# A kernel of four attention mixers: TensorE multiplies a matrix of ones into spare PSUM banks in its gaps

## The chip, the core and the metric

The kernel runs on one core of a Trainium2 chip. The metric is the time of one execution on the device in microseconds (us); the median of several executions is compared. Five engines work side by side, each on an instruction stream of its own, and meet only through semaphores: TensorE (PE in the profile), VectorE (DVE), ScalarE (ACT), GpSimd (POOL) and SyncE (SP), which here issues DMA transfers. The profile also shows the clock that was granted to TensorE, as a share of full speed; it has two levels, 1.2 and 2.4 GHz, shown as 0.50 and 1.00.

## The reference

A sequence of 1024 tokens with 1024 features goes through two blocks of two mixers each. All arithmetic is in fp32.

```python
def first_block(x, ...):
    y = gla_mixer(x, gla_w_in, gla_w_a2, gla_b_a2, gla_norm_g, gla_w_out)
    x = layer_norm(DEEPNORM_ALPHA * x + y, ln_g[0], ln_b[0])
    k_sh, v_sh = shared_kv(x, w_kv)
    y = dilated_mixer(x, swa_w_in, swa_w_out, k_sh, v_sh)
    return layer_norm(DEEPNORM_ALPHA * x + y, ln_g[1], ln_b[1])

def second_block(x, c, positions, ...):
    for i in range(2):
        shift, scale, gate = modulation(c, ada_w[i], ada_b[i])
        h = rmsnorm(x, norm_g[i]) * (1.0 + scale) + shift
        y = diff_attention(h, ...) if i == 0 else mla(h, ...)
        x = x + gate * y
    return rmsnorm(x, final_norm_g)
```

`gla_mixer` is gated linear attention (4 heads, chunks of 64), `dilated_mixer` is causal sliding-window attention in three groups of dilation 1, 4 and 16 (8 query heads, 2 key and value heads), whose three results are weighted by a softmax of their log-sum-exps. `diff_attention` has 8 heads with two softmax maps each, `mla` has 8 heads with low-rank queries, keys and values. Each mixer begins with a wide projection and ends with an output projection of 1024 by 1024.

## The kernel before, in words

The program is a row of phases, each written by hand for all five engines: `gate_phase`, `gla_phase`, `out_phase(0)`, the sliding-window phase (SWA), `out_phase(1)`, the differential attention phase (DA), `out_phase(2)`, the two phases of MLA, and `out_phase(3)`. A phase is one block: its engines start together and meet at a barrier at its end. Activations lie transposed, features in 8 tiles of 128 partitions (`k` counts them), tokens along the free axis in two halves of 512.

**Projections.** A product of fp32 matrices is made of three matmuls in the type fp32r: each operand is split into a rounded part (`hi`) and a rest (`lo`), and hi·hi, lo·hi and hi·lo are added up in one PSUM bank. For every `k`, half and slot of the weights that gives three matmuls of 128 x 512, for instance lines L199 to L201, L828 to L830, L1306 to L1308 or L1407 to L1409. SP loads the weights slot by slot (512 KB), POOL splits them (L108 and L110, semaphore `w_ready`). The activations are split by ACT (`x_hi`) and DVE (`x_lo`). PE waits for `w_ready` and for the `lo` part of each tile.

**`gate_phase`** (from L140). POOL sets the tile `ones` (128 x 128, fp32) with a memset at L179 and splits the first two slots. PE makes 48 matmuls in slot 0 (L199 to L201). ACT and DVE split their result (`a_hi`, `a_lo`, L225), and PE goes on with the gate's second projection (L132 to L134).

**`out_phase(idx)`** (L724). PE runs `unit(half, slot)` for 2 x 8 units (L828 to L830). Some of their products were made in the phase before: `EARLY` (L721) says up to which `k`, so that in `out_phase(1)` and `out_phase(2)` the first half lacks only `k` = 7 when the phase begins, in `out_phase(0)` `k` = 5 to 7, in `out_phase(3)` all. The units rotate over PSUM banks and wait for `evac`, which DVE signals when it has added a bank to the residual (L988). Then come the sums over features for the norm: `first_sum` and `second_sum` multiply `ones` by a tile of sums (L845). Between and after them `next_slot(half, ...)` makes the first projections of the next phase, again at L828 to L830; it waits for `lo2_ready`, which DVE signals tile by tile as it subtracts (L1040, line L976 for the first split of a phase). `out_phase(1)` ends one block of the model and begins the next (`both` in the code), so it has two norms in a row, and a sum of squares at L884. `out_phase(3)` is the end of the program (`final`).

**SWA.** PE's stream for a head is: scores with pieces of the next head's projections in between (`fill`, L1306 to L1308), a transpose of the log-sum-exps (L1419), more pieces, a transpose of the softmax totals once a DMA has brought them (wait for `total_in`, L1426), then the transposes of the probabilities (`turn_p`, L1377) and the weighted sums. In the last head there is no next head: PE makes the early part of the output projection instead, `out_products(k)` for `k` = 0 and 1 ahead of L1426 and `k` = 2 to 4 behind it (L1407 to L1409).

```python
                else:
                    out_products(0)
                    out_products(1)
                pe.wait_ge(m.total_in, h * 48 + 48)
                nc.tensor.transpose(turn(1)[:, 0:96], ...).then_inc(m.bt_done, 1)   # L1426
```

**DA.** Its last instructions on PE are `out_products(6)` and `square_sum(7, 1)`, which multiplies `ones` by the squares of the last head's output (L1851). After them the last feature tile of the attention output is normalised by DVE and ACT, and `out_phase(2)` splits it.

Of the kernel before, what the change touches and what calls it, by code (L numbers as in the profile page):

```python
# [27 lines left out]
P = 128  # L28
# [108 lines left out]
    return mm  # L137

def vec(g, name, j=0):  # L140
    return g.vecs[:, VEC[name] + j:VEC[name] + j + 1]

# [7 lines left out]
def gate_phase(nc, g):  # L150

    s0 = FIRST["gate"]
    with ExitStack() as ctx:
        a_hi = ctx.enter_context(nc.sbuf_tensor("a_hi", [P, 1, S], F32R))
        a_lo = ctx.enter_context(nc.sbuf_tensor("a_lo", [P, 1, S], F32R))
        x_in = [nc.alloc_semaphore(f"x_in{i}") for i in range(4)]
        m = semaphores(nc, "gate_", "const_in x_hi_ready x_lo_ready a_hi_ready a_lo_ready".split())
        block = ctx.enter_context(nc.Block())

        @block.sync
        def _(sp):
            for i in range(4):
                sp.dma_start(g.o_t[:, 2 * i:2 * i + 2, :], g.x_t[2 * i:2 * i + 2].rearrange("k p s -> p k s"))\
                    .then_inc(x_in[i], 16)
                if i < 2:
                    sp.dma_start(g.w_raw[:, i, :], g.w_slots[i]).then_inc(g.raw_full[i], 16)
            sp.dma_start(g.vecs[:, :], g.vecs_in).then_inc(m.const_in, 16)
            sp.dma_start(g.ident[:, :], g.ident_in).then_inc(m.const_in, 16)
            for u in range(2):  # L170
                sp.wait_ge(g.raw_free, u + 1)
                sp.dma_start(g.w_raw[:, u, :], g.w_slots[2 + u]).then_inc(g.raw_full[u], 16)
            sp.wait_ge(g.raw_free, s0 + 3)
            sp.dma_start(g.w_raw[:, 0, :], g.w_slots[s0 + 4]).then_inc(g.raw_full[0], 16)
            sp.wait_ge(m.const_in, 32)

        @block.gpsimd
        def _(pool):
            nc.gpsimd.memset(g.ones[:, :], 1.0)  # L179
            for u in range(2):  # L180
                pool.wait_ge(g.raw_full[u], 16)
                pool.sem_inc(g.split_begun, 1)
                nc.gpsimd.tensor_scalar(g.w_hi[:, u, :], g.w_raw[:, u, :], 1.0, 0.0, ALU.mult, ALU.add)
                pool.drain()
                nc.gpsimd.tensor_tensor(g.w_lo[:, u, :], g.w_raw[:, u, :], g.w_hi[:, u, :], ALU.subtract)\
                    .then_inc(g.w_ready, 1)
                pool.drain()
                pool.sem_inc(g.raw_free, 1)
            split_slot(nc, pool, g, s0 + 2, 0)

        @block.tensor
        def _(pe):
            pe.wait_ge(g.w_ready, s0 + 1)
            for k in range(KT):
                pe.wait_ge(m.x_lo_ready, k + 1)
                w = slice(k * P, (k + 1) * P)
                for half in range(2):
                    dst, cols = g.pj[:, 0, half * HALF:(half + 1) * HALF], slice(half * HALF, (half + 1) * HALF)
                    nc.tensor.matmul(dst, g.w_hi[:, 0, w], g.x_hi[:, k, cols], start=(k == 0), stop=False)  # L199
                    nc.tensor.matmul(dst, g.w_hi[:, 0, w], g.x_lo[:, k, cols], start=False, stop=False)  # L200
                    mm = nc.tensor.matmul(dst, g.w_lo[:, 0, w], g.x_hi[:, k, cols], start=False, stop=(k == KT - 1))  # L201
            mm.then_inc(g.slot_done, 1)
            pe.wait_ge(g.w_ready, s0 + 2)
            pe.wait_ge(m.a_lo_ready, 1)
            for h in range(GLA_HEADS):
                for half in range(2):
                    cols = slice(half * HALF, (half + 1) * HALF)
                    mm = project_half(nc, g, gate_banks(g, h)[:, cols], 1, half, a_hi, a_lo, range(1), first_block=h)
            mm.then_inc(g.slot_done, 1)

        @block.scalar
        def _(act):
            for k in range(KT):
                act.wait_ge(x_in[k // 2], 16)
                nc.scalar.copy(g.x_hi[:, k, :], g.o_t[:, k, :]).then_inc(m.x_hi_ready, 1)
            act.wait_ge(g.slot_done, s0 + 1)
            nc.scalar.copy(a_hi[:, 0, :], g.pj[:, 0, :]).then_inc(m.a_hi_ready, 1)

        @block.vector
        def _(dve):  # L220
            for k in range(KT):
                dve.wait_ge(m.x_hi_ready, k + 1)
                nc.vector.tensor_tensor(g.x_lo[:, k, :], g.o_t[:, k, :], g.x_hi[:, k, :], ALU.subtract).then_inc(m.x_lo_ready, 1)
            dve.wait_ge(m.a_hi_ready, 1)
            nc.vector.tensor_tensor(a_lo[:, 0, :], g.pj[:, 0, :], a_hi[:, 0, :], ALU.subtract).then_inc(m.a_lo_ready, 1)  # L225
# [498 lines left out]
def out_phase(nc, g, idx):  # L724
# [7 lines left out]
    with ExitStack() as ctx:  # L732
# [22 lines left out]
        LAST_IN_BANK = [max((j for j in range(n) if BANK[j] == BANK[n]), default=None) for n in range(2 * KT)]  # L755
        w_of = lambda k: (g.w_hi[:, k, :], g.w_lo[:, k, :]) if k < 2 else (own_hi[:, k - 2, :], own_lo[:, k - 2, :])
        UNITS = 2 * KT
        PASS_ONE = {10: (0, 1), 11: (2, 3), 12: (4, 5), 13: (6, 7)}
        PASS_TWO = {11: (0, 1), 12: (2, 3), 13: (4, 5), 14: (6, 7)}

# [64 lines left out]
        def _(pe):  # L825
# [6 lines left out]
            def unit(half, slot):  # L832
                n = half * KT + slot
                if half == 0:
                    pe.wait_ge(g.w_ready, s0 + slot + 1)
                if LAST_IN_BANK[n] is not None:
                    pe.wait_ge(m.evac, LAST_IN_BANK[n] + 1)
                for k in range(first if (half, slot) in begun else 0, KT):
                    if slot == 0 and k >= first:
                        pe.wait_ge(m.split, split_of(half, k))  # L840
                    mm = products(pj_bank(BANK[n]), *w_of(slot), half, k)
                mm.then_inc(g.slot_done if half else m.unit_done, 1)
# [28 lines left out]
            for slot in range(KT):  # L871
                unit(1, slot)
                if slot == 1:
                    first_sum(0)
                    second_sum(0)
            if both:
                pe.wait_ge(m.acc3_ready, 1)
                column_sums(acc[:, 0, :], bank(1)).then_inc(m.ss2_done, 1)
                first_sum(1)
                second_sum(1)  # L880
                next_slot(0, range(KT), (0, 1))
                for k in range(KT):
                    pe.wait_ge(m.sq2_ready, KT + k + 1)
                    mm = nc.tensor.matmul(bank(3), g.ones[:, :], sq2[:, k % 2, :], start=(k == 0), stop=(k == KT - 1))  # L884
                    mm.then_inc(m.sq2_used if k < KT - 1 else m.ss2_done, 1)
                next_slot(1, range(KT), (0, 1))
            elif final:
                second_sum(1)
            else:
                next_slot(0, range(4))  # L890
                first_sum(1)
                next_slot(0, range(4, 6))
                second_sum(1)
                next_slot(0, range(6, KT))
                if center:
                    next_slot(0, range(KT), (1,))
                next_slot(1, range(KT), (0, 1) if center else (0,))

        @block.scalar
# [241 lines left out]
def swa_phase(nc, g):  # L1141
# [19 lines left out]
    with ExitStack() as ctx:  # L1161
# [14 lines left out]
        m = semaphores(nc, "swa_", names)  # L1176
# [118 lines left out]
        def _(pe):  # L1295
# [26 lines left out]
            def alone(kv):  # L1322
                pending = None
                before = "k"
                if kv == 0:
                    pe.sem_inc(m.half_done, 2)
                for kind, j, slot, nz in standalone(kv):
                    free = []
                    if slot > 1:
# [14 lines left out]
            def head(kv, hh, h, nxt):  # L1344
# [54 lines left out]
                def out_products(k):  # L1399

                    if k == 0:
                        pe.wait_ge(g.w_ready, s0 + SLOTS["swa"] + 2)
                        pe.wait_ge(m.j_dve, (z + 1 - G * (kv + 1)) * 2)
                    pe.wait_ge(m.o_lo_ready, k + 1)
                    w = slice(k * P, (k + 1) * P)
                    for slot in range(2):
                        nc.tensor.matmul(proj(slot), g.w_hi[:, slot, w], g.x_hi[:, k, cols[0]], start=(k == 0), stop=False)  # L1407
                        nc.tensor.matmul(proj(slot), g.w_hi[:, slot, w], g.x_lo[:, k, cols[0]], start=False, stop=False)
                        nc.tensor.matmul(proj(slot), g.w_lo[:, slot, w], g.x_hi[:, k, cols[0]], start=False, stop=False)  # L1409
# [12 lines left out]
                else:  # L1422
                    out_products(0)
                    out_products(1)
                pe.wait_ge(m.total_in, h * 48 + 48)
                nc.tensor.transpose(turn(1)[:, 0:96], back[0:96, :], g.ident[0:96, 0:96]).then_inc(m.bt_done, 1)  # L1426
                if nxt:
# [259 lines left out]
def da_phase(nc, g):  # L1687
# [7 lines left out]
    with ExitStack() as ctx:  # L1695
# [89 lines left out]
        def _(pe):  # L1785
# [139 lines left out]
            heads(pe, head)  # L1925
            out_products(HEADS - 2)
            square_sum(HEADS - 1, 1)

        @block.scalar
        def _(act):  # L1930
# [886 lines left out]
```

## Time and profile before

| | |
|---|---|
| time, median of 3 executions | 2870.19 us (2868.14 to 2872.62) |
| profiled execution, its own time | 2870.51 us |
| its span (first to last instruction) | 2868.7 us |
| mean granted TensorE clock | 0.983 |
| PE busy | 2729.3 us (95%), 14046 records |
| DVE busy | 1561.8 us (54%) |
| ACT busy | 1182.8 us (41%) |
| POOL busy | 1020.0 us (36%) |
| DMA | 161.24 MB, mean 56 GB/s |

The profile's times are those of one execution; a busy PE counts matmuls at whichever clock they ran, so a stretch at clock 0.50 is busy for twice as long with the same work. Idle time in front of an instruction is shown with what ended it, in the form [idle <-engine and tile].

### The profile page before, as it was taken

What the parts mean: (1) busy time and instruction counts of PE and PEld (TensorE: products, weight loads), DVE (VectorE), ACT (ScalarE), POOL (GpSimd) and SP (SyncE); (2) the same over time, 40 slices, a digit from 0 to 9 for tenths busy, and PEclk for the clock granted to TensorE, in tenths of its full rate; (3) what the DMA queues carried; (4) which work ended last, traced back from release to release, by engine and by line L of the source; (5) the groups of instructions that cost most, each with busy time, mean ns of one, the idle gap of its engine ahead of it and who ended that gap; (6) DMA issues with size and microseconds to landing.
All of it is one profiled execution on the core that took longest, in us unless ns stands there. A gap on an engine that the chain in (4) does not pass through costs nothing. (4 is left out here: it accounts for less than half of the span.)

```text
span 2868.7 us, 37297 instructions
## 1 busy us (share of the span) xinstructions
PE 2729.3 (95%) x14046; PEld 2215.5 (77%) x14046; DVE 1561.8 (54%) x2005; ACT 1182.8 (41%) x2011; POOL 1020.0 (36%) x550
## 2 busy tenths in 40 slices
PE   7999999989999999979899999999889999999988
PEld 6887887778888888867577777777677777888866
DVE  6765665724555055556765655665734326555553
ACT  4233133324444244443545555455623425444432
POOL 4553453154444554422143232433031342323240
PEclk9999999999999999989899999999999999999999
DMA  4223423211110111022111011111031110000021
GB/s 162 96 70 118 133 81 106 77 66 38 37 37 31 43 33 37 30 96 74 54 37 45 30 45 30 44 38 37 16 125 66 44 45 23 15 8 15 8 96 59
DMA packets 56920, 161.24 MB, mean 56 GB/s; under 512 B 8272, under 2 KB 9936, under 8 KB 56784
## 3 DMA queue, kind: packets, MB, share of 16 engines
q1 hardware_dynamic: 49584, 133.13, 14.0%
q10 hardware_dynamic: 7200, 26.22, 2.8%
q8 instruction: 96, 1.57, 0.2%
q14 instruction: 40, 0.33, 0.0%
HBM read 133.99 MB, written 17.99 MB: 53 GB/s over the span
## 5 line engine op out<-in xcount | busy, mean ns | idle before, releaser
L108 POOL TENSOR_SCALAR w_hi<-w_raw 128x1024 fp32r<-128x1024 f32 x124 | 135.8, 1095 | 971.7 <-PE pj L1801 362.2
L110 POOL TENSOR_TENSOR w_lo<-w_raw,w_hi 128x1024 fp32r<-128x1024 f32 x124 | 306.3, 2470 | 18.4 <-issue 5.0
L1306 PE MATMUL pj<-x_hi,w_hi 128*128 128x512 f32 x672 | 278.2, 414 | 7.6 <-POOL w_lo L110 4.1
L1308 PE MATMUL pj<-x_hi,w_lo 128*128 128x512 f32 x672 | 263.2, 392 | 0.0
L1307 PE MATMUL pj<-x_lo,w_hi 128*128 128x512 f32 x672 | 262.8, 391 | 0.0
L132 PE MATMUL pj<-x_hi,w_hi 128*128 128x512 f32 x544 | 218.7, 402 | 3.3 <-DVE gate_cumsum L576 3.0
L134 PE MATMUL pj<-x_hi,w_lo 128*128 128x512 f32 x544 | 212.6, 391 | 0.0
L133 PE MATMUL pj<-x_lo,w_hi 128*128 128x512 f32 x544 | 212.4, 390 | 0.0
L1799 PE MATMUL pj<-x_hi,w_hi 128*128 128x512 f32 x448 | 196.3, 438 | 0.0
L2078 DVE TENSOR_REDUCE da_neg_max<-at 128x1 f32<-128x1024 f32 x128 | 150.5, 1217 | 78.4 <-PE at L1827 78.2
L1801 PE MATMUL pj<-x_hi,w_lo 128*128 128x512 f32 x448 | 176.5, 394 | 0.0
L1800 PE MATMUL pj<-x_lo,w_hi 128*128 128x512 f32 x448 | 175.6, 392 | 0.0
L1571 DVE TENSOR_TENSOR swa_q<-pj,swa_cos 128x512 f32<-128x512 f32 x60 | 57.3, 960 | 191.1 <-PE pj L1308 190.7
L1306 PEld LDWEIGHTS pj<-x_hi,w_hi 128*128 128x128 f32 x672 | 126.8, 189 | 36.2 <-DVE o_t L1610 6.5
L828 PE MATMUL pj<-x_hi,out_w_hi 128*128 128x512 f32 x384 | 152.6, 397 | 0.1
L830 PE MATMUL pj<-x_hi,out_w_lo 128*128 128x512 f32 x384 | 150.3, 391 | 0.0
L829 PE MATMUL pj<-x_lo,out_w_hi 128*128 128x512 f32 x384 | 150.2, 391 | 0.0
L1308 PEld LDWEIGHTS pj<-x_hi,w_lo 128*128 128x128 f32 x672 | 126.4, 188 | 27.7
L1307 PEld LDWEIGHTS pj<-x_lo,w_hi 128*128 128x128 f32 x672 | 126.9, 189 | 23.8
L1968 ACT COPY da_p_t<-pj 128x512 f32<-128x512 f32 x128 | 74.9, 585 | 159.8 <-PE pj L1835 155.4
L910 ACT ACTIVATE out_squares<-o_t 128x512 f32<-128x512 f32 x64 | 40.4, 632 | 228.3 <-DVE o_t L997 114.2
L1845 PEld LDWEIGHTS pj<-da_p_t,da_v 128*128 128x128 f32 x1024 | 125.0, 194 | 11.4 <-ACT da_p_t L1968 6.6
(408 smaller groups left out, 6776.3 us busy)
## 6 DMA issues: line engine op xcount, KB each, us to landing
w_raw<-w_slots SPq DMA_DIRECT2D x158, 512.0 KB, 3.5
o_t<-ada_t ACTq DMA_DIRECT2D x24, 512.0 KB, 3.5
ada_row<-ada_t ACTq DMA_DIRECT2D x24, 512.0 KB, 3.5
x_res<-o_t SPq DMA_DIRECT2D x24, 512.0 KB, 2.8
o_t<-x_res SPq DMA_DIRECT2D x24, 512.0 KB, 6.1
da_swapped<-da_raw SPq DMA_DIRECT2D x56, 128.0 KB, 2.3
o_t<-x_t SPq DMA_DIRECT2D x4, 1024.0 KB, 9.1
o_t<-x_t SPq DMA_DIRECT2D x8, 512.0 KB, 5.6
```

The costliest lines, as they stand in the source:

```text
L110: nc.gpsimd.tensor_tensor(g.w_lo[:, u, :], g.w_raw[:, u, :], g.w_hi[:, u, :], ALU.subtract)\
L132: nc.tensor.matmul(dst, w_hi, x_hi[:, k, cols], start=(j == 0), stop=False)
L133: nc.tensor.matmul(dst, w_hi, x_lo[:, k, cols], start=False, stop=False)
L134: mm = nc.tensor.matmul(dst, w_lo, x_hi[:, k, cols], start=False, stop=(j == n - 1))
L828: nc.tensor.matmul(dst, w_hi[:, w], g.x_hi[:, k, cols[half]], start=(k == 0), stop=False)
L1306: nc.tensor.matmul(proj(half), g.w_hi[:, u, w], g.x_hi[:, k, cols[half]], start=(k == 0), stop=False)
L1307: nc.tensor.matmul(proj(half), g.w_hi[:, u, w], g.x_lo[:, k, cols[half]], start=False, stop=False)
L1308: mm = nc.tensor.matmul(proj(half), g.w_lo[:, u, w], g.x_hi[:, k, cols[half]], start=False, stop=(k == KT - 1))
L1799: nc.tensor.matmul(proj(half), g.w_hi[:, u, w], g.x_hi[:, k, cols[half]], start=(k == 0), stop=False)
L1800: nc.tensor.matmul(proj(half), g.w_hi[:, u, w], g.x_lo[:, k, cols[half]], start=False, stop=False)
L1801: mm = nc.tensor.matmul(proj(half), g.w_lo[:, u, w], g.x_hi[:, k, cols[half]], start=False, stop=(k == KT - 1))
L2078: nc.vector.tensor_reduce(nm[:, col:col + 1], map_banks(c), AX.X, ALU.max, negate=True).then_inc(m.nm_ready, 1)
```

## The change

A new helper `keep_busy` issues `n` fp32 matmuls of `ones` (128 x 128) by `ones` (128 x 128) into a PSUM bank that holds nothing at that time. It is called at 18 places in PE's streams, 456 matmuls in all; nothing reads their results. The memset of `ones` now signals a semaphore `ones_ready`, for which PE waits at the start of the program. At two places a wait for `evac` stands ahead of the new matmuls. No other instruction is added, removed or put in another order, and only PE's stream and that semaphore change.

```diff
+def keep_busy(nc, g, spare, n):
+
+    for _ in range(n):
+        nc.tensor.matmul(spare[:, 0:P], g.ones[:, :], g.ones[:, :], start=True, stop=True)
...
-            nc.gpsimd.memset(g.ones[:, :], 1.0)
+            nc.gpsimd.memset(g.ones[:, :], 1.0).then_inc(m.ones_ready, 1)
...
         @block.tensor
         def _(pe):
+            pe.wait_ge(m.ones_ready, 1)
+            keep_busy(nc, g, g.pj[:, 0, :], 72)
             pe.wait_ge(g.w_ready, s0 + 1)
...
             pe.wait_ge(g.w_ready, s0 + 2)
+            keep_busy(nc, g, g.at, 18)
             pe.wait_ge(m.a_lo_ready, 1)
...
+        IDLE = {0: {5: 8, 6: 12}, 1: {7: 16}, 2: {7: 14}, 3: {0: 14}}[idx]
...
                 for k in range(first if (half, slot) in begun else 0, KT):
+                    if n == 0 and k in IDLE:
+                        keep_busy(nc, g, bank(0), IDLE[k])
                     if slot == 0 and k >= first:
                         pe.wait_ge(m.split, split_of(half, k))
...
             if both:
+                keep_busy(nc, g, bank(2), 14)
                 pe.wait_ge(m.acc3_ready, 1)
                 column_sums(acc[:, 0, :], bank(1)).then_inc(m.ss2_done, 1)
+                keep_busy(nc, g, bank(2), 32)
                 first_sum(1)
                 second_sum(1)
+                pe.wait_ge(m.evac, UNITS)
+                keep_busy(nc, g, pj_bank(0), 24)
                 next_slot(0, range(KT), (0, 1))
+                keep_busy(nc, g, pj_bank(1), 10)
                 for k in range(KT):
                     pe.wait_ge(m.sq2_ready, KT + k + 1)
...
+                keep_busy(nc, g, pj_bank(1), 42)
                 next_slot(1, range(KT), (0, 1))
             elif final:
+                keep_busy(nc, g, bank(2), 14)
                 second_sum(1)
...
+                if not center:
+                    pe.wait_ge(m.evac, UNITS)
+                    keep_busy(nc, g, pj_bank(1), 28)
                 next_slot(1, range(KT), (0, 1) if center else (0,))
...
                 if kv == 0:
                     pe.sem_inc(m.half_done, 2)
+                    keep_busy(nc, g, g.at, 28)
...
                         pe.wait_ge(g.w_ready, s0 + SLOTS["swa"] + 2)
                         pe.wait_ge(m.j_dve, (z + 1 - G * (kv + 1)) * 2)
+                        keep_busy(nc, g, proj(0), 36)
                     pe.wait_ge(m.o_lo_ready, k + 1)
...
                     out_products(0)
                     out_products(1)
+                    keep_busy(nc, g, turn(1), 38)
                 pe.wait_ge(m.total_in, h * 48 + 48)
...
             square_sum(HEADS - 1, 1)
+            keep_busy(nc, g, map_banks(0), 36)
```

Line numbers of the changed kernel are shifted: the new matmuls stand at L143, what was L199 is L207, L828 is L838, L845 is L857, L1407 is L1431, L1426 is L1451, L1851 is L1876.

In the last head of SWA, PE's stream in the changed kernel is this (x36 and x38 are repetitions; the two transposes are those of the log-sum-exps and of the totals):

```order
L1443 MATMUL pj<-ident,swa_lse 96x128
L143 MATMUL pj<-ones 128x128 x36
L1431 MATMUL pj<-x_hi,w_hi 128x512
L1432 MATMUL pj<-x_lo,w_hi 128x512
L1433 MATMUL pj<-x_hi,w_lo 128x512
...
L143 MATMUL pj<-ones 128x128 x38
L1451 MATMUL pj<-ident,swa_total_t 128x96
L1431 MATMUL pj<-x_hi,w_hi 128x512
```

Before, the four triples of `out_products` followed the first transpose at once, and the second transpose followed them at once.

Between DA and `out_phase(2)` PE's stream in the changed kernel is this (the branch rows are the end of one block, where the engines meet, and the start of the next):

```order
L1876 MATMUL pj<-da_o_rstd,ones 128x512
L143 MATMUL at<-ones 128x128 x36
L1720 UNCONDITIONAL_BRANCH
L834 UNCONDITIONAL_BRANCH
L143 MATMUL at<-ones 128x128 x14
L838 MATMUL pj<-x_hi,w_hi 128x512
```

Before, nothing stood between `square_sum` (L1851) and the first matmul of `out_phase(2)` (L828) but the two branches.

## Rows read from the trace of the kernel before

**Rows 1.** Stretches and their sum: us, PE busy (x), PEclk, DMA share, GB/s.

```profile
28.20:31.61 3.41, 3.05 (x7) 0.50 0.21 40
...
594.81:598.23 3.42, 3.42 (x10) 0.50 0.42 143
...
1270.65:1277.48 6.83, 4.99 (x12) 0.50 0.80 282
...
2093.26:2100.09 6.83, 4.55 (x11) 0.50 0.76 255
...
sum 99.64, PE 67.63; mean PE 4.23
```

**Rows 2.** Groups, timeline (start us, us, ..., [idle before <-releaser]) and stretches: fp32 matmuls.

```profile
L845 PE MATMUL at<-out_sum,ones 128*128 128x512 f32 x26 | 15.0, 682 | 8.5 <-DVE out_sum L992 4.2 <-DVEq L1011 2.5 <-DVEq L1022 1.9
...
1801.86 1.95 PE L1845 MATMUL pj<-da_p_t,da_v 128*128 128x128 f32 x16
1803.56 0.48 PE L1799 MATMUL pj<-x_hi,w_hi 128*128 128x512 f32 x1
...
1197.60:1208.20 10.60, 10.60 (x98) 1.00 0.01 2
```

**Rows 3.** Timeline, start of out_phase(1), ACT and PE.

```profile
1270.64 1.15 ACT L903 ACTIVATE x_hi<-o_t 128x512 fp32r<-128x512 f32 x2 [4.52 <-PEq L1161]
...
1272.49 0.77 PE L828 MATMUL pj<-x_hi,w_hi 128*128 128x512 f32 x1 [3.47 <-DVE x_lo L976]
...
1276.46 0.63 PE L828 MATMUL pj<-x_hi,out_w_hi 128*128 128x512 f32 x1
...
1280.40 0.39 PE L828 MATMUL pj<-x_hi,out_w_hi 128*128 128x512 f32 x1
...
1281.08 0.39 PE L828 MATMUL pj<-x_hi,out_w_hi 128*128 128x512 f32 x1
```

**Rows 4.** Timeline, gate phase, POOL and PE.

```profile
0.75 0.20 POOL L179 MEMSET ones<- 128x128 f32 x1 [0.29 <-POOLq L2810]
...
12.28 0.80 PE L199 MATMUL pj<-x_hi,w_hi 128*128 128x512 f32 x1 [12.28 <-POOL w_lo L185]
...
28.56 0.77 PE L132 MATMUL pj<-a_hi,w_hi 128*128 128x512 f32 x1 [2.45 <-DVE a_lo L225]
```

**Rows 5.** Timeline, start of out_phase(0), DVE.

```profile
486.09 1.43 DVE L988 SCALAR_TENSOR_TENSOR o_t<-o_t,pj 128x512 f32<-128x512 f32 x2
```

**Rows 6.** Timeline, start of SWA, PE.

```profile
593.69 0.50 PE L1306 MATMUL pj<-x_hi,w_hi 128*128 128x512 f32 x1 [4.06 <-POOL w_lo L110]
```

**Rows 7.** Timeline, last head of SWA, DVE and PE.

```profile
1234.18 0.69 DVE L1610 SCALAR_TENSOR_TENSOR o_t<-o_t,pj 128x512 f32<-128x512 f32 x1 [2.61 <-ACT o_t L1504]
...
1236.49 0.77 PE L1407 MATMUL pj<-x_hi,w_hi 128*128 128x512 f32 x1 [4.55 <-DVE x_lo L1616]
...
1246.16 0.42 PE L1426 MATMUL pj<-ident,swa_total_t 96*128 96x96 f32 x1 [5.07 <-DMA swa_total_t<-swa_total_lse]
...
1252.31 0.93 PE L1377 MATMUL pj<-ident,swa_p 128*128 128x128 f32 x7
```

**Rows 8.** Timeline, end of out_phase(1), DVE and PE.

```profile
1379.55 1.63 DVE L1040 SCALAR_TENSOR_TENSOR x_lo<-out_scaled,modulation,x_hi 128x512 fp32r<-128x512 f32 x2
...
1400.69 0.79 PE L828 MATMUL pj<-x_hi,w_hi 128*128 128x512 f32 x1 [5.18 <-DVE x_lo L1040]
```

**Rows 9.** Timeline, start of out_phase(2), PE.

```profile
2095.54 0.76 PE L828 MATMUL pj<-x_hi,w_hi 128*128 128x512 f32 x1 [6.61 <-DVE x_lo L976]
```

**Rows 10.** Timeline, end of out_phase(2), PE.

```profile
2195.45 0.50 PE L828 MATMUL pj<-x_hi,w_hi 128*128 128x512 f32 x1 [0.54 <-DVE x_lo L1040]
```

**Rows 11.** Timeline, start of out_phase(3), DVE and PE.

```profile
2757.83 15.28 DVE L976 SCALAR_TENSOR_TENSOR x_lo<-o_t,x_hi 128x512 fp32r<-128x512 f32 x16 [1.02 <-ACT x_hi L903]
...
2770.97 0.40 PE L828 MATMUL pj<-x_hi,w_hi 128*128 128x512 f32 x1
```

**Rows 12.** Timeline, end of the program, PE.

```profile
2856.10 1.12 PE L845 MATMUL at<-out_sum,ones 128*128 128x512 f32 x2 [2.46 <-DVEq L1011]
```

More of the change, by code:

```diff
@@ L157, in gate_phase @@
         x_in = [nc.alloc_semaphore(f"x_in{i}") for i in range(4)]
-        m = semaphores(nc, "gate_", "const_in x_hi_ready x_lo_ready a_hi_ready a_lo_ready".split())
+        m = semaphores(nc, "gate_", "const_in ones_ready x_hi_ready x_lo_ready a_hi_ready a_lo_ready".split())
         block = ctx.enter_context(nc.Block())
```

## Prediction

> **What bounds the kernel now.** The page comes first: TensorE (PE) is busy for 2729.3 of the span's 2868.7 us, the next engine, DVE, for 54% of it. So the time is PE's own stream plus the gaps in it, and a shift of PE's real work at one place stays in the end time unless a later wait takes it up. The mean granted clock is 0.983, so I next cut the span at each change of clock [rows 1]: all stretches at 0.50 together last 99.64 us, with 67.63 us of PE work, 4.23 us in each of 16 stretches. Work at half clock takes twice its time, so the most that a perfect cure could give is 67.63 / 2 = 33.8 us. Each stretch begins at a gap, and PE then works on at half clock for some 3 to 5 us [rows 1]. Last I read the timeline at each of the 18 new calls, for the gap there and what ends it.
>
> **The price of one new matmul.** It is fp32 by fp32, 128 x 128 by 128 columns. The kernel has one just like it in operands, type and size: the product of probabilities and values in DA. Eight of these, recorded as 16, start at 1801.86, and the next instruction starts at 1803.56 [rows 2]: 1.70 / 8 = **0.2125 us each**. That an fp32 matmul leaves two records is seen also at L845, with 26 records for 13 calls in the program [rows 2]. At half clock I take twice that, 0.425 us. The ordinary 128 x 512 matmul scales so: at half clock nine take 1276.46 - 1272.49 = 3.97 us, some 0.43 each after the opening one; at full clock three take 0.68, 0.2275 each [rows 3]. The bounds for a new matmul are 0.106 (one record alone) and 0.425; I take 0.2125, since that row is of the same kind and at the same clock.
> After a gap I let the new matmuls run at half clock for 4.2 us [rows 1], which is 10, and the rest at full clock; behind PE work without a gap all run at full clock.
>
> **Site by site** (+ is later than before).
>
> *Gate start, 72.* `ones` is set at 0.95 [rows 4], so they start at about 1.1 us. 10 at half clock take 4.2, 62 at full clock 13.2: end at 18.5. Before, the first real matmul started at 12.28, when the weights came, and the 48 ended at 28.56 - 2.45 = 26.11 [rows 4]. Now they run warm from 18.5, 48 x 0.2275 = 10.9: end 29.5, with a semaphore's delay 29.6. **+3.5** (3.0 to 4.6). The gap of 11 us holds only about 42 of 72.
> *Gate, 18* behind `w_ready`: 18 x 0.2125 = 3.8 in a gap of 2.45 [rows 4], +1.3 or so; half of 3.05 us of cold work [rows 1] is saved. **-0.35** (-1.0 to +0.4).
> *out_phase(0), 8 and 12.* PE's third unit reuses a bank that DVE must empty first; DVE's L988 takes 0.7 us a tile from 486.09 on [rows 5] and sets that time either way. **0** (-0.5 to +0.5).
> *SWA start, 28.* The gap is 4.06 before 593.69 [rows 6], so it begins at 589.6, and PE had been busy until then, so they run warm: 28 x 0.2125 = 5.95, from 590.0 to 595.95, +2.25; saved is half of 3.42 [rows 1], 1.7. **+0.55** (0 to 2.2).
> *SWA, last head, 36 and 38.* The 36 stand behind `j_dve`, that is DVE's L1610, which ends at 1234.18 + 0.69 = 1234.87 [rows 7]; 1.6 us later, at 1236.49, the real work could start. PE has been idle for 3 us by then. 10 at half clock 4.2, 26 x 0.2125 = 5.5: end at 1244.7. Twelve real matmuls warm, 2.7: 1247.4. Then 38 x 0.2125 = 8.1: 1255.5. The transpose of the totals that waits behind them ran at 1246.16, as soon as its DMA had landed [rows 7]: it is 9.35 late. Behind it, 18 real matmuls now take 4.1 us warm, and `turn_p`, which started at 1252.31 [rows 7], starts at 1259.75. Queued behind that transpose are DVE's weights for the three groups and all of `turn_p`, PE has no gap of a microsecond up to the end of the phase, so the shift stays. **+7.4** (6 to 9).
> *out_phase(1), start, 16.* The barrier opens at 1270.6 (ACT's first instruction [rows 3]); 16 x 0.2125 = 3.4: 1274.0 instead of 1272.49, +1.5. Half of 4.99 cold us [rows 1] is saved. **-1.0** (-2.5 to +2.4, if the clock fell in the idle time ahead).
> *out_phase(1), end, 14, 32 and 24.* They delay the first `next_slot` by over 4 us, but that had been going at DVE's pace: the last of DVE's `x_lo` lands at 1379.55 + 1.63 = 1381.18 [rows 8] and sets the end. **0** (-0.4 to +0.5).
> *There, 10 and 42.* 10 fit. The 42 start when the squares are summed, where PE fell idle, at 1400.69 - 5.18 = 1395.5 [rows 8]; 42 x 0.2125 = 8.9, to 1404.4 for 1400.69, +3.7. Saved is half of the cold work behind the gap, which at 3.1 to 4.6 us [rows 1] is 1.5 to 2.3; I take 1.8. **+1.9** (1.4 to 2.4).
> *DA end, 36, and out_phase(2), 14.* PE fell idle at 2095.54 - 6.61 = 2088.93 [rows 9]. 36 x 0.2125 = 7.65 ends at 2096.6, so PE reaches the barrier later than the others, and ACT and DVE, who must still split the last tile behind it, start later too: as in out_phase(1) that takes 1272.49 - 1270.64 = 1.85 us [rows 3], covered by the 14, 2.98 us. First real matmul at 2099.75 for 2095.54, +4.2; saved is half of 4.55 [rows 1]. **+2.0** (1.4 to 3.1).
> *out_phase(2), end, 28.* PE waits for DVE tile after tile there anyway [rows 10]. **0** (-0.3 to +0.5).
> *out_phase(3), start, 14.* The first slot goes at the pace of DVE's 16 splits, 15.28 / 16 = 0.955 each, from 2757.83 on [rows 11]: the eighth, with the idle time between them in the timeline, ends at about 2768.3. A warm PE could begin the second slot 1.1 us later, at 2769.4, for 2770.97 [rows 11]; but between splits the clock may fall again. Half: **-0.8** (-1.6 to 0).
> *Program end, 14.* 2.98 in a gap of 2.46 [rows 12], on the path to the end. **+0.4** (0 to 0.9).
>
> Sum: 3.5 - 0.35 + 0.55 + 7.4 - 1.0 + 1.9 + 2.0 - 0.8 + 0.4 = **+13.6 us**. The profiled execution took 2870.51 us, 0.3 above the median of 2870.19, so I predict 2884.1, rounded to **2884.0 us**. The waits for `ones_ready` and `evac` cost nothing beside that: DVE has done the latter when PE gets there, since it must finish those banks before the sums.
>
> **Rivals.**
> *Half the price (faster).* If one new matmul costs one record, 0.106 us warm and 0.2125 cold, each group fits its gap: the 72 end at 10.8, before the weights. Then only the saved cold work is left: gate start -2.55, gate -1.6, SWA start -1.7, last head -0.35, out_phase(1) start -2.45, its end -0.4 and -1.5, DA to out_phase(2) -2.1, out_phase(3) -0.9: -13.6, 2856.9 us. The sign turns halfway, near 0.16 us. For it: `ones` is already PE's stationary tile, and one record is that short. Against: the eight in DA, all back to back, took 1.70 us and not 0.85. Chance 0.10.
> The Trainium skill ("TensorE: Matmul & The Clock Gate", Back-to-back issue gap) gives 134 cycles for 128 columns, which is 0.056 us at 2.4 GHz. With two records that makes 0.112 us for a new matmul (my estimate), and the sum would be about -13; the row shows 0.106 for one record and 0.2125 for the pair, so it disagrees with that reading, and I go by the row.
> *The clock does not rise or hold (the change does not do what it says).* If multiplying ones doesn't count as work, each costs 0.425: +19 at the gate start, +25 in SWA, +12 and +14 at the next two overfull places, 2940 us. Against: a stretch of 10.60 us with nothing but fp32 matmuls and transposes kept clock 1.00 [rows 2]. Chance 0.03.
> *Slack takes up the overshoot.* If the shift at the gate start and in the last head is half taken up by a later wait (weights at `w_ready`, the probabilities that DVE must scale before `turn_p`), 5.5 us go away: 2878.6; with the other terms at their lower ends some 2874. For it: POOL's weights end several gaps. Against: none of a microsecond follows before the phase's end in SWA. Chance 0.09.
>
> **How the numbers follow.** The forecast as summed has 0.78. My own bounds, not all at one end together, give 2876 to 2892. With the third rival the range goes down to 2872; what is left out is the half price, the failing clock and some tails. Range **2872 to 2892**. A difference of up to 0.2%, 5.7 us, is about what a measurement of this kernel can tell from none. Faster by more (below 2864.5): 0.11, the first rival with a little for a price in between. Within (to 2875.9): 0.08, from the lower part of the third rival and the in-between prices. Slower: 0.81.
>
> **What would show it.** In the profile after: the new matmuls at L143 at 0.21 us for each pair of records, 912 in all; the gate's first real matmul at about 18.5 us; the transpose of the totals some 9 us late against its DMA, without idle time before it; ACT's first split in out_phase(2) some 3 us later against DA's end; a mean clock above 0.99 with PE busier by 456 x 0.2125 = 97 us for the new work, less some 30 for what ran cold. I would be wrong if the pairs go at about 0.11 us, if the stretches at 0.50 stay, or if an overfull site is followed by a gap that shrinks by as much.

## The result and the profile after

The changed kernel takes 2894.51 us (median of 4, 2891.52 to 2896.58) against 2870.59 us (median of 4, 2868.14 to 2872.62) for the kernel before: ratio 1.008, 95% interval 1.0068 to 1.0092. That is 23.9 us slower. The forecast had the sign and the mechanism, but at +13.6 us a little more than half of the size, and the time lies 2.5 us above the range.

The head of the page of the changed kernel, and its queue of instruction loads (packets, MB, share):

```profile
span 2892.1 us, 39116 instructions
...
PE 2807.8 (97%) x14958; PEld 2306.8 (80%) x14958; DVE 1567.8 (54%) x2005; ACT 1182.8 (41%) x2011; POOL 1020.6 (35%) x550
...
q8 instruction: 103, 1.69, 0.2%
```

PE is busier, and the clock is better: these are all the stretches that the profile shows at 0.50 in the changed kernel (columns as in [rows 1]).

```profile
42.18:45.59 3.41, 3.02 (x7) 0.50 0.95 296
1230.02:1233.43 3.41, 3.41 (x13) 0.50 0.00 0
1240.26:1247.09 6.83, 5.58 (x26) 0.50 0.02 4
2387.13:2390.54 3.41, 3.17 (x8) 0.50 0.46 154
2769.43:2776.26 6.83, 5.62 (x13) 0.50 0.00 0
2789.91:2793.32 3.41, 3.41 (x10) 0.50 0.85 262
2885.48:2892.09 6.61, 0.00 (x0) 0.50 0.85 317
sum 33.91, PE 24.21; mean PE 3.46
```

Half-clock PE work fell from 67.63 us [rows 1] to 24.21, and 5.58 of the 24.21, in the third stretch, are new matmuls; of the old work 18.63 us are left. So the change does what it says: (67.63 - 18.63) / 2 = 24.5 us of slow running is gone, though at several places PE waited for DVE anyway and that gave nothing. Neither sum counts the opening of the program, for which the profile shows 1.00: there the first real matmuls of the kernel before follow each other at 0.43 us until 17.99, and the first new ones of the changed kernel at 0.427 until 4.6. The gain is paid for with more than it gives. The payment stands in PE's timeline. First the start of the program, against [rows 4]:

```profile
1.01 18.06 PE L143 MATMUL pj<-ones 128*128 128x128 f32 x144 [1.01 <-POOL ones L185]
18.82 0.48 PE L207 MATMUL pj<-x_hi,w_hi 128*128 128x512 f32 x1
...
29.61 0.39 PE L209 MATMUL pj<-x_hi,w_lo 128*128 128x512 f32 x1
```

The 72 (144 records) end at 18.82; the first real matmul is 6.5 us late, and the last of the 48, being all at full clock, 3.9 us. Then the last head of the sliding-window phase, against [rows 7]:

```profile
1241.51 10.95 PE L143 MATMUL pj<-ones 128*128 128x128 f32 x72 [3.68 <-POOL w_lo L110]
1252.22 0.48 PE L1431 MATMUL pj<-x_hi,w_hi 128*128 128x512 f32 x1
...
1255.05 8.64 PE L143 MATMUL pj<-ones 128*128 128x128 f32 x76
1263.53 0.25 PE L1451 MATMUL pj<-ident,swa_total_t 96*128 96x96 f32 x1
```

Here the price can be read: 38 of them take 1263.53 - 1255.05 = 8.48 us, **0.223 each** at full clock. The 36 take 10.71 us, of which 5.6 lie in the half-clock stretch from 1240.26 on. No idle time stands before the transpose of the totals any more; PE itself is what is late there.

At the end of out_phase(1), where the 42 stand, and between DA and out_phase(2) (PE, then ACT), against [rows 8, 9]:

```profile
1410.17 9.54 PE L143 MATMUL pj<-ones 128*128 128x128 f32 x84
1419.47 0.48 PE L838 MATMUL pj<-x_hi,w_hi 128*128 128x512 f32 x1
...
2106.33 8.20 PE L143 MATMUL at<-ones 128*128 128x128 f32 x72
2114.83 3.36 PE L143 MATMUL at<-ones 128*128 128x128 f32 x28 [0.30 <-PEq L1720]
2117.95 0.48 PE L838 MATMUL pj<-x_hi,w_hi 128*128 128x512 f32 x1
...
2114.80 1.15 ACT L925 ACTIVATE x_hi<-o_t 128x512 fp32r<-128x512 f32 x2 [5.46 <-PEq L1720]
```

ACT, whose last work in DA ends at 2109.35, waits 5.46 us at the barrier for PE's 36 to end. Before, it waited 1.91 us there:

```profile
2093.69 1.15 ACT L903 ACTIVATE x_hi<-o_t 128x512 fp32r<-128x512 f32 x2 [1.91 <-PEq L1695]
```

The 3.55 us between the two are the wait that the change made new.

If each real PE instruction of the one trace is matched with the same one of the other, the difference of their starts is the delay gathered so far. By place, in us:

| place | forecast | delay added, from the two traces |
|---|---|---|
| gate, 72 and 18 | +3.15 | +3.8 |
| GLA, nothing added | 0 | +1.1 |
| start of out_phase(0) and of SWA | +0.55 | +1.0 |
| SWA up to its last head | 0 | -0.2 |
| last head, 36 and 38 | +7.4 | +9.7 |
| start of out_phase(1) | -1.0 | -0.6 |
| end of out_phase(1) | +1.9 | +2.4 |
| DA, nothing added | 0 | +0.3 |
| DA end and out_phase(2) | +2.0 | +2.7 |
| MLA, nothing added | 0 | +2.7 |
| start of out_phase(3) | -0.8 | +0.1 |
| end of the program | +0.4 | +0.4 |
| sum | +13.6 | +23.4 |

The difference of the two spans is 2892.1 - 2868.7 = 23.4 us. Each trace is one execution, and executions of the kernel before alone run from 2867.84 to 2876.56 us over all the runs here, so a term of a microsecond or two may be that execution's alone.

The +2.7 in MLA has nothing added near it. 1.5 of it arise here, after and before, at the same barrier:

```profile
2387.37 0.76 PE L132 MATMUL at<-mla_latents_hi,w_hi 128*128 128x512 f32 x1 [2.63 <-PEq L2177]
```

```profile
2367.14 0.47 PE L132 MATMUL at<-mla_latents_hi,w_hi 128*128 128x512 f32 x1 [2.63 <-PEq L2151]
```

The gap is 2.63 us in both, but now the clock falls behind it (0.50 from 2387.13 to 2390.54) and before it did not: 0.76 us against 0.47 for the first matmul. The gap comes 20.2 us later than before; that this shift is what the clock answers to is an inference. Another 1.1 us arise in MLA's last products, behind a gap of 1.56 us in both: there the clock stands at 0.50 for 6.83 us from 2769.43 on, where it stood so for 3.41 before. The delay of MLA's last matmul, after and before, is 2778.58 - 2755.70 = 22.9 us, before the first new matmul of out_phase(3) runs at 2780.08:

```profile
2778.58 0.39 PE L2480 MATMUL pj<-x_hi,mla_v_lo 128*128 128x512 f32 x1
```

```profile
2755.70 0.39 PE L2454 MATMUL pj<-x_hi,mla_v_lo 128*128 128x512 f32 x1
```

### The profile page after: what moved, and what is told of

The parts are those of the page before. It is cut to its first block and busy times, and to the rows that moved or that the text cites. A ratio compares the mean times of both kernels' runs of the same rounds, so it can differ in the third digit from the quotient of the medians.

```text
span 2892.1 us, 39116 instructions
## 1 busy us (share of the span) xinstructions
PE 2807.8 (97%) x14958; PEld 2306.8 (80%) x14958; DVE 1567.8 (54%) x2005; ACT 1182.8 (41%) x2011; POOL 1020.6 (35%) x550
## 3 DMA queue, kind: packets, MB, share of 16 engines
HBM read 133.99 MB, written 17.99 MB: 53 GB/s over the span
## 5 line engine op out<-in xcount | busy, mean ns | idle before, releaser
L838 PE MATMUL pj<-x_hi,out_w_hi 128*128 128x512 f32 x384 | 151.6, 395 | 1.7 <-DVE o_t L1010 1.7
```

The costliest lines, as they stand in the source:

```text
L838: nc.tensor.matmul(dst, w_hi[:, w], g.x_hi[:, k, cols[half]], start=(k == 0), stop=False)
```

## The experiments

Theory **P**: price times count against the gap, as above. All ratios are to the kernel before, run on the same chip.

### Half the counts, and a version fitted to the gaps

```diff
-            keep_busy(nc, g, g.pj[:, 0, :], 72)
+            keep_busy(nc, g, g.pj[:, 0, :], 36)
...
-        IDLE = {0: {5: 8, 6: 12}, 1: {7: 16}, 2: {7: 14}, 3: {0: 14}}[idx]
+        IDLE = {0: {5: 4, 6: 6}, 1: {7: 8}, 2: {7: 7}, 3: {0: 7}}[idx]
```

and so at all 18 places.

> Every call issues half as many matmuls of ones. Theory P (the loss is overshoot: each fp32 product of ones takes PE 0.223 us at full clock and 0.427 at half clock, as the changed kernel's rows show, and the full counts do not fit their gaps): half the counts fit nearly all gaps, the 36 at the start end at about 11.7 us, before the weights at 12.28, and the saved cold work remains: 7 to 13 us below the kernel before, 2857 to 2864 us. Rival C (the clock falls elsewhere instead, or the saved cold work was hidden anyway): within 4 us of the kernel before, 2867 to 2874 us, with new stretches at half clock. Rival S (slack takes up overshoot, so counts hardly matter): still 15 us or more slower than before.

Measured: 2868.95 us, ratio 0.9989 (0.998 to 0.9998). Halving takes some 26 us off the changed kernel, so rival S is out. But only 3.3 us are gained on the kernel before: the time that C forecast. Its profiled execution is the slowest of its 11, at 2871.95 us. Of e1_half's stretches at half clock, the first, with the sum of all:

```profile
334.20:337.61 3.41, 3.41 (x11) 0.51 0.75 272
...
sum 54.43, PE 39.84; mean PE 3.62
```

and the gap ahead of it, in e1_half, and the same gap in the kernel before:

```profile
332.34 0.70 PE L399 MATMUL at<-gla_v,decayed_k 64*128 64x256 f32 x4 [1.22 <-ACT decayed_k L522]
```

```profile
334.94 0.70 PE L390 MATMUL at<-gla_v,decayed_k 64*128 64x256 f32 x4 [1.22 <-ACT decayed_k L513]
```

In GLA the clock falls behind the gap of 1.22 us that cost nothing before; in the shifts that takes 1.5 us of the 2.6 gained until then. MLA's barrier takes another 1.6. So overshoot is the loss (P), and what a fitting count saves is in part lost at gaps that are not filled (C).

The fitted version has the halved counts, except for 7 in place of 8 at the start of out_phase(1) and in the last head:

```diff
+                    keep_busy(nc, g, turn(1), 18)
                     out_products(0)
                     out_products(1)
-                    keep_busy(nc, g, turn(1), 38)
+                    keep_busy(nc, g, turn(1), 20)
```

with none in `out_products`.

> The halved counts, but in the last head of the sliding-window phase 18 stand ahead of the wait for DVE in another bank, 20 ahead of the totals, and 7 instead of 8 at the start of out_phase(1). Theory P: the last head no longer loses 2.5 us there but saves up to 1.5 of its cold work, so the time is 2 to 4 us below e1_half, 2864 to 2867 us. Rival C (the clock falls elsewhere instead) or a new stall in the differential attention: no better than e1_half, 2868 us or more.

Measured: 2868.36 us, ratio 0.9988 (0.9979 to 0.9997), above what P said and in what C said. The last head saves 0.2 us now, where e1_half loses 1.2, and the total is not measurably better. These two are the best versions tried, 0.1% below the kernel before.

### One place at a time

> The changed kernel without the 36 and 38 in the last head of the sliding-window phase. Theory P: this place alone made 9.6 us of the loss by the shift between the two traces, so the time falls by 8 to 11 us to about 2885 us, and the transpose of the totals starts again at its DMA. Rival S (part of the shift would be taken up later): a fall of 3 to 5 us, 2890 us.

> The changed kernel without the 72 at the start of the program. Theory P: the first real matmul starts at 12.3 us again, at half clock, and the time falls by 3 to 4.5 us to about 2890.5 us. Rival S: the weights that follow are late anyway, a fall of less than 1.5 us.

> The changed kernel without the 42 before the last next_slot of out_phase(1), the 36 at the end of the differential attention, the 14 at the start of out_phase(2) and the 14 at the start of out_phase(3). Theory P by the shifts in the trace: 2.95 + 2.7 + about 1 less, a fall of 5 to 8 us to about 2888 us, although these stretches run at half clock again. Rival (what these matmuls give by keeping the clock outweighs their length): no fall, or a rise of up to 4 us.

Measured: e4_no_late 2889.88 us, ratio 1.006 (1.0047 to 1.0074), 4.6 us below the changed kernel by the medians and 5.7 by the ratios (1.008 - 1.006 = 0.0020 of 2870.59), at the lower end of what P said. The sum is right by luck, for the parts are not: by the shifts between its trace and that of the kernel before, the end of out_phase(1) adds 1.3 us without the 42, as against 2.4 with them, but the clock then falls also behind the barrier at which DA begins, which adds 1.4; the end of DA and out_phase(2) give back their 2.7, as P said; and MLA, where nothing was edited, adds nothing in place of 2.7. The stretches at half clock from the last `next_slot` of out_phase(1) into DA in e4_no_late, and the one in the kernel before:

```profile
1413.82:1420.64 6.82, 5.93 (x14) 0.50 0.00 0
1430.88:1434.30 3.42, 3.42 (x10) 0.50 0.29 56
```

```profile
1400.36:1403.77 3.41, 3.08 (x7) 0.50 0.00 0
```

So at the 42 the rival of that run is nearer than P: what they cost in length they give back in clock, some microseconds later.

But e2_no_swa_last took 2896.39 us, ratio 1.0082 (1.0068 to 1.0096), and e3_no_gate72 2898.24 us, ratio 1.0094 (1.0079 to 1.011). Neither is faster than the changed kernel, against P and even against S.

Yet at the place itself P was right. The last head in e2_no_swa_last:

```profile
1243.89 0.77 PE L1430 MATMUL pj<-x_hi,w_hi 128*128 128x512 f32 x1 [4.56 <-DVE x_lo L1639]
...
1253.65 0.42 PE L1449 MATMUL pj<-ident,swa_total_t 96*128 96x96 f32 x1 [4.31 <-DMA swa_total_t<-swa_total_lse]
```

The gaps are back, and the delay against the kernel before grows by only 0.9 us there instead of 9.7. The time went elsewhere: through DA, where nothing was changed, the delay grows by 7.6 us in e2_no_swa_last and by 10.9 in e3_no_gate72, as against 0.3 in the changed kernel. (Some expectations name 12.6 for e3_no_gate72; matched instruction by instruction it is 10.9.) At the first turn of DA's loop over heads PE stood still for no reason that the profile names, in e3_no_gate72:

```profile
1704.39 0.51 PE L1847 MATMUL at<-da_k_hi_,da_q_hi_ 64*128 64x512 f32 x2 [2.37 <-issue]
...
1707.48 0.79 PE L1851 MATMUL at<-da_k_lo_,da_q_hi_ 64*128 64x512 f32 x1 [0.88 <-issue]
```

and in the kernel before:

```profile
1690.66 0.49 PE L1823 MATMUL at<-da_k_hi_,da_q_hi_ 64*128 64x512 f32 x2 [0.74 <-issue]
```

Behind each of the two turns of e3_no_gate72 the clock then stood at 0.50 for 6.83 us, from 1705.25 and from 1879.33 on, so its 10.9 us are for the most part the stops and the half-clock work behind them.

```profile
q8 instruction: 96, 1.57, 0.2%
```

### Moving the code without adding work

A semaphore increment that nobody waits for moves all code behind it by one instruction. In the kernel before:

```diff
         @block.tensor
         def _(pe):
+            for _ in range(84):
+                pe.sem_inc(m.pad, 1)
             pe.wait_ge(g.w_ready, s0 + 1)
```

> The kernel before, with 84 semaphore increments ahead of PE's first instruction (nobody waits for them; PE waits there until 12.28 us anyway). They take no time on the path but move all later PE code by 84 instructions, as far as 21 fp32 matmuls with their weight loads. Theory L (PE's stalls at the turn of the loop over heads in the differential attention depend on where the loop's code lies, and that is where the 7.6 and 12.6 us of e2 and e3 came from): this phase gets some 5 to 13 us longer, with idle time of PE marked issue at the loop's turns, and the time rises by as much, to 2877 to 2885 us. Rival N (those stalls come from a DMA or from chance, not from the code's place): within 3 us of the kernel before.

> The kernel before with 64 semaphore increments at the start, 10 us inside PE's first wait, so without the late start of e5. Theory L says that the place decides, and not how many there are: the differential attention's length may change by anything from 0 to 12 us, and the time goes with it and with nothing else. Rival N: the time of the kernel before within 2 us.

Measured: e5_before_pad84 2885.04 us, ratio 1.0041 (1.0027 to 1.0055); e11_before_pad64 2879.33 us, ratio 1.0025 (1.0016 to 1.0034). The 84 end a little late (the first matmul starts at 13.78 us), the 64 do not. The kernel is slower by 0.41 and 0.25% with not one matmul more, and at most 1.5 us of the first is the late start, so the times that N forecast are out. DA takes 6.0 us more in e5_before_pad84, in good part at the loop's turns:

```profile
1696.28 0.50 PE L1825 MATMUL at<-da_k_hi_,da_q_hi_ 64*128 64x512 f32 x2 [1.08 <-issue]
...
1699.46 0.38 PE L1829 MATMUL at<-da_k_lo_,da_q_hi_ 64*128 64x512 f32 x1 [1.54 <-issue]
```

In e11_before_pad64 DA takes 4.2 us more, but not at the loop's turns: there PE waits longer for DVE. From the waits in DA (us in total, times, longest), of e11_before_pad64 and of the kernel before:

```profile
PE pj L1837 <- DVE da_p L2091: 13.2, 13, 1.7
```

```profile
PE pj L1835 <- DVE da_p L2089: 8.5, 10, 1.5
```

So stalls at the loop's turn are only one form that the loss takes, and in e11_before_pad64 theory L, which allowed any time up to 12 us more, does not have the mechanism: these waits go back to a DMA, as N had it (see the last experiment).

With the place held, the single removals can be asked again. Two of four attempts did it without cost of their own:

> e3_no_gate72 with 32 semaphore increments (0.157 us each by the runs with more of them, so 5 us inside PE's first wait of 12) ahead of PE's first matmul: 278 + 8 matmuls' worth of code ahead of the loop in the differential attention. Theory L, with a step of 16 KB: the place is as in the changed kernel, this phase gets less than 2 us longer instead of 12.6, the time falls by 7 to 11 us against e3, to 2887 to 2891 us, which is also 3 to 6 us below the changed kernel. Rival N: as e3, 2896 to 2900 us.

> e2_no_swa_last with 20 semaphore increments in each of the two gaps where the 36 and 38 had stood (3.1 us in gaps of 4.5 and 5), so that the later code lies as with 286 matmuls ahead of the loop in the differential attention. Theory L: this phase gets less than 2 us longer instead of 7.6 in e2, and the 9.6 us that the last head no longer loses come through: 2885 to 2889 us. Rival N: as e2, 2894 to 2898 us.

Measured: e10_no72_pad32 2891.13 us, ratio 1.0062 (1.0049 to 1.0076); e12_no_swa_pad20_20 2887.55 us, ratio 1.0059 (1.0045 to 1.0072). Each is its twin without the increments less 7.1 and 8.8 us, as L said (9.2 and 6.6 by the ratios). In e10_no72_pad32 the loop's turn reads

```profile
1704.27 0.50 PE L1849 MATMUL at<-da_k_hi_,da_q_hi_ 64*128 64x512 f32 x2 [1.03 <-issue]
...
1705.53 0.39 PE L1853 MATMUL at<-da_k_lo_,da_q_hi_ 64*128 64x512 f32 x2
```

with no second stop, and DA's growth is 3.1 us in the one, where L said less than 2, and 1.2 in the other. Against the changed kernel the 72 at the start are thus worth 3.4 us and the 36 and 38 some 7.0 us by the medians, 5.2 and 6.0 by the ratios, for 3 to 4.5 and 8 to 11 by P. The intervals of the ratios overlap that of the changed kernel, so neither value is sharp; in the trace of e10_no72_pad32, its slowest execution, the 3.7 us that the start gives back are lost again in DA and MLA.

The other two were spoilt by the increments themselves, 0.157 us each:

> e3_no_gate72 with 288 semaphore increments where the 72 fp32 matmuls (288 instructions with their weight loads) stood: no such matmul at the start, but all later PE code lies where it lies in the changed kernel. Theory L: the differential attention loses no more than 1 us again, and the time is 3 to 5 us below the changed kernel, 2890 to 2893 us, if the increments end before about 12.3 us. Rival N: as e3, 2897 to 2900 us.

> e2_no_swa_last with 40 semaphore increments ahead of PE's first matmul, 276 + 10 matmuls' worth of code ahead of the differential attention's loop instead of 276. Theory L, if the place counts in steps of 16 KB (64 such matmuls): 286 lies as the changed kernel's 350 does, the differential attention loses no more than 1 us, and the time falls by 6 to 9 us against e2, to about 2887 to 2890 us. Rival N, or another step: as e2, 2895 to 2898 us.

Measured: e6_no72_pad288 2922.79 us, ratio 1.0177 (1.0164 to 1.019): the 288 kept PE from its first matmul until 45.20 us, 32.9 later than before. Less the 32.8 by which that is later than in e3_no_gate72, it is 2890.0, inside what L said, but DA still grew by 4.6 us where L said 1. e7_no_swa_pad40 2896.82 us, ratio 1.0085 (1.0072 to 1.0098), no faster than e2_no_swa_last: its 40 held the first matmul back by 5.0 us more than there, while DA grew by 1.6 for 7.6.

### The same instructions, half as long

```diff
-        nc.tensor.matmul(spare[:, 0:P], g.ones[:, :], g.ones[:, :], start=True, stop=True)
+        nc.tensor.matmul(spare[0:64, 0:64], g.ones[:, 0:64], g.ones[:, 0:64], start=True, stop=True)
```

> The changed kernel with the same 456 matmuls at the same places, so the same code length, but each of 64 x 64 by 64 columns in place of 128 x 128 by 128: half as long, an estimate of 0.11 us from the 0.223 that the rows of the changed kernel show. Theory P (the slowdown is overshoot, that is price times count against the gap): 22 to 30 us below the changed kernel, 2864 to 2872 us, as with half the counts. Rival K (the longer code or the added instructions as such cost the time): little below the changed kernel, 2882 us or more.

Measured: 2874.81 us, ratio 1.0009 (0.9999 to 1.0019), 19.7 us below the changed kernel, with the same number of instructions at the same places. The last head again:

```profile
1232.27 4.41 PE L143 MATMUL pj<-ones 128*64 128x64 f32 x72 [3.67 <-POOL w_lo L110]
1236.61 0.50 PE L1431 MATMUL pj<-x_hi,w_hi 128*128 128x512 f32 x1
...
1239.56 4.65 PE L143 MATMUL pj<-ones 128*64 128x64 f32 x76
1244.13 0.30 PE L1451 MATMUL pj<-ident,swa_total_t 96*128 96x96 f32 x1
```

As the rows show, these are 128 x 64 by 64 columns. At (1244.13 - 1239.56) / 38 = 0.120 us each they fit, and the place costs nothing. At the end of out_phase(1) e9_half_price is 5.1 us ahead of the kernel before, and 3.6 behind the barrier at which DA begins, where the clock falls; the rest of DA takes 4.3 back, the end of DA gives 1.3, and MLA's barrier takes 1.7. It misses P's range by 3 us for that reason, and rival K by more. Its code in DA lies where the changed kernel's does, yet DA grew by 4.3 us here and 0.3 there: the place alone does not fix the loss.

The trace shows what else does. In DA, POOL makes three products in a row when a DMA has brought the tile `da_swapped`. In the kernel before the first starts at 1569.47, and DVE's product for `da_p` comes as the second (1571.82 to 1574.19) ends:

```profile
1569.47 2.38 POOL L1763 TENSOR_TENSOR da_swapped<-da_swapped,rope_sin 128x1024 f32<-128x1024 f32 x1 [1.09 <-DMA da_swapped<-da_raw]
...
1574.13 0.74 DVE L2087 TENSOR_SCALAR da_p<-da_p,da_rden 128x1024 f32<-128x1024 f32 x1
```

In e9_half_price the same DMA lands some 2 us later against its issue, so DVE's product comes as POOL's second one begins, takes 2.96 us instead of 0.74, and PE waits:

```profile
1567.91 2.37 POOL L1788 TENSOR_TENSOR da_swapped<-da_swapped,rope_sin 128x1024 f32<-128x1024 f32 x1 [3.24 <-DMA da_swapped<-da_raw]
...
1570.22 2.96 DVE L2113 TENSOR_SCALAR da_p<-da_p,da_rden 128x1024 f32<-128x1024 f32 x1
1570.23 2.40 POOL L1789 TENSOR_TENSOR da_raw<-da_raw,rope_cos 128x1024 f32<-128x1024 f32 x1
...
1576.56 0.66 PE L1860 MATMUL pj<-ident,da_p 128*128 128x128 f32 x4 [1.66 <-DVE da_p L2115]
```

Over the 14 traces the two waits rise together, from 14.6 us of POOL for this DMA and 8.5 of PE for `da_p` (e1_half) to 23.0 and 13.2 (e11_before_pad64); the kernel before has 14.7 and 8.5, e9_half_price 20.0 and 11.8. The stops at the loop's turn are separate. Idle time of PE in DA marked issue is 2.1 to 2.5 us in the six kernels whose loop lies alike by L's step (the changed one, e6, e7, e9, e10, e12), 1.6 to 2.1 in the kernel before, e1, e4, e8 and e11, and 3.6, 6.0 and 5.1 in e2, e3 and e5.

## Why the prediction was wrong in size

**Right.** The price was taken from the right row [rows 2]: a pair of records is one matmul, and it is 0.223 us, not the 0.106 or 0.112 on which the rival half the price rested. e9_half_price shows what that rival would have been like: at 0.12 us the sites fit, though even then its 2856.9 us would not have come, for e9_half_price took 2874.81. The four sites that were forecast as overfull are, the three forecast as paced by DVE [rows 5, 8, 10] cost nothing (out_phase(0) +0.1, out_phase(1)'s end up to the 10 0.0, out_phase(2)'s end 0.0). The clock did rise and hold, so the second rival is out, and no slack took up the overshoot.

**Mis-sized terms of the sum.** The last head was the largest, +9.7 for +7.4. Its price was 5% too low (0.0107 x 74 = 0.8 us), and this was there to see: the last of the sixteen records starts at 1803.53, so that fifteen steps take 1.67 us, 0.111 each and 0.223 for a pair. The prediction divided by the start of the next instruction, which is of another kind and starts 0.03 us behind that record.

```profile
1803.53 0.28 PE L1845 MATMUL pj<-da_p_t,da_v 128*128 128x128 f32 x1
```

Further, the half-clock stretch under the 36 held 5.6 us of them, not 4.2, which makes 0.7 more; the rest is that PE could start them only at 1241.51, some 0.7 us later than assumed, behind POOL's weights. The terms of the 42 and of the 36 and 14 at DA's end were short by 0.5 and 0.7, of which the price alone makes 0.45 and 0.54 (42 and 50 times 0.0107). For the 18 in the gate phase the prediction's own numbers give 3.8 - 2.45 - 1.5 = -0.15 and not -0.35; measured is -0.1, and +3.9 for the 72 in place of +3.5.

**The step that failed.** The sum left out every place that is not edited, as if a shift changed nothing there: MLA +2.7, GLA +1.1 and DA +0.3 are 4.1 us of the missing 9.8. In MLA the clock fell at a barrier where it had held, and for longer at the last gap; in GLA it is a wait of 0.93 us for DVE, which itself stood 2.25 us for a DMA and before 0.82. With the last head, +9.7 for +7.4, they are 6.4 us. And "Half: -0.8" for out_phase(3) was +0.1: the clock fell again at 2789.91, in the second slot's matmuls, behind a gap of 1.81 us that the 14 do not fill. In the range there was no room for these together.

**What was only luck.** That DA came out at +0.3. In the changed kernel its waits grow by 1.8 us, most of it one wait for DVE, and 1.6 come back because the clock holds where it fell before (2038.65 to 2042.06). The same edit with two calls fewer loses 7.6 us there, with one call fewer 10.9. The sum of the prediction has nothing of either kind.

**Not settled.** Why the DMA of `da_swapped` lands later in some kernels, and whether it would in another execution of the same one, since each has a single trace; and why the clock falls behind a gap in one kernel and not in another. The runs show that 64 and 84 more instructions at the start cost 7 and 12 us, and by which waits, but not why those waits arise. That code is loaded in steps of 16 KB is a guess that the stops in five runs (e6, e7, e9, e10, e12) agree with.

## What to carry to other kernels

Filler work is work in order: it must be priced by a row of the same kind, operands and size, counted in instructions and not in records, and kept below the gap as the semaphores leave it, cold start included; a filler that ends late costs its overshoot, less the clock that it keeps, and one that ends early costs only a little clock. When a single place is undone to test it, read the untouched loops as well: holding the place of the later code kept the stops at the loop's turn away here, but not the waits for DVE. A delay by place, from matching the same instructions in two traces, tells the effect from such changes, which were several microseconds here.

## What the runs showed of the hardware

- An fp32 matmul of 128 x 128 by 128 columns takes 0.223 us back to back at full clock; of 128 x 64 by 64 columns 0.120. The Trainium skill ("TensorE: Matmul & The Clock Gate", Back-to-back issue gap) has 134 cycles for 128 columns, and "FP8 and Floating Point Precision" (TensorE Precision Notes) four passes for true FP32: 4 x 134 cycles at 2.4 GHz make 0.223 (my estimate), which is the number measured.
- The same idle time can keep or lose the clock: 2.63 us at MLA's barrier and 1.22 us in GLA cost nothing in the kernel before and 1.5 us each in another, which reaches the first 20.2 us later (the changed kernel) and the second 2.6 us earlier (e1_half).
- The same DVE product of 128 x 1024 took 0.74 us where it came as a product of POOL ended (kernel before) and 2.96 where it came as one began (e9_half_price); the landing of a DMA that POOL waits for set which of the two.
- Semaphore increments on PE take 0.157 us each (45.20 / 288, e6_no72_pad288), and 64 of them in an idle stretch at the start change the time of the whole program by 0.25% (0.16 to 0.34).
